# Small loads on GpSimd's queue, and score products of two heads issued in turns

**Profile.** One profiled execution on the slowest core, in us unless ns is written; L12 is line 12 of the kernel. 1 busy time (PEld: TensorE's weight loads), 2 busy tenths in 40 slices (PEclk: granted clock), 3 DMA queues, 4 the chain that ended last, 5 costly groups with the idle time before them and its releaser, 6 DMA issues. The chain is left out here.

```text
span 2075.0 us, 28613 instructions
## 1 busy us (share of the span) xinstructions
PE 1645.9 (79%) x9586; PEld 892.1 (43%) x9586; DVE 536.2 (26%) x1317; ACT 406.8 (20%) x698; POOL 196.3 (9%) x249
## 2 busy tenths in 40 slices
PE   4899998899958887777775688988859877787784
PEld 3345554444524433333332544554545433333332
DVE  2253642254351100000000323543541100100012
ACT  1332242142221110100101321142321111010011
POOL 0033300000000000000001013201000000000001
PEclk9999998888969999999998698998969999999997
DMA  6922333382249999999995321121149999999993
GB/s 256 327 118 122 122 122 122 123 323 82 77 175 397 404 414 409 406 408 405 407 411 237 161 81 41 41 81 41 60 168 387 412 414 417 418 408 409 416 419 136
DMA packets 87677, 538.40 MB, mean 259 GB/s; under 512 B 13352, under 2 KB 14632, under 8 KB 27584
## 3 DMA queue, kind: packets, MB, share of 16 engines
q1 hardware_dynamic: 71616, 496.65, 59.2%
q0 software_dynamic: 9008, 28.35, 4.1%
q10 hardware_dynamic: 6992, 12.62, 1.6%
HBM read 511.33 MB, written 26.25 MB: 259 GB/s over the span
## 5 line engine op out<-in xcount | busy, mean ns | idle before, releaser
L613 PE MATMUL bank<-ring,featT 128*64 128x256 f32 (+1 forms) x2560 | 370.0, 435 | 98.5 <-DMA ring<-in_w_expert 70.5
L613 PEld LDWEIGHTS bank<-ring,featT 128*64 128x64 f32 x2560 | 176.6, 140 | 281.0 <-DMA ring<-in_w_expert 127.1
L613 PE MATMUL bank<-featT 128*64 128x512 f32 (+5 forms) x1248 | 251.7, 504 | 45.1 <-DVE featT L1902 23.4
L613 PE MATMUL bank<-hT,ring 128*128 128x512 f32 (+1 forms) x672 | 267.9, 557 | 18.6 <-ACT hT L1023 18.6
L1897 DVE TENSOR_TENSOR featT<-featT,bank 128x256 f32<-128x256 f32 x64 | 27.0, 421 | 860.2 <-PE bank L613 847.0
L613 PEld LDWEIGHTS bank<-hT,ring 128*128 128x128 f32 x672 | 132.2, 200 | 142.8 <-issue 127.1
L613 PEld LDWEIGHTS bank<-featT 128*64 128x64 f32 (+2 forms) x1248 | 99.9, 149 | 164.1 <-issue 76.1
L613 PE MATMUL bank<-ring,hT 128*128 128x512 f32 (+1 forms) x256 | 103.6, 559 | 0.0
L613 PE MATMUL bank<-scratch,featT 128*64 128x256 f32 x512 | 65.6, 401 | 40.0 <-DMA scratch<-in_w_expert 39.0
L613 PE MATMUL bank<-featT,ring 128*128 128x512 f32 (+1 forms) x256 | 91.2, 503 | 4.0 <-ACTq L1113 2.2
L613 PE MATMUL bank<-mats,sq 128*128 128x1 f32 (+1 forms) x376 | 59.6, 285 | 40.6 <-SPq L542 27.7
(11 more groups left out here) (226 smaller groups left out, 1684.3 us busy)
## 6 DMA issues: line engine op xcount, KB each, us to landing
ring<-in_w_expert SPq DMA_DIRECT2D x192, 1024.0 KB, 28.2
featT<-in_w_expert SPq DMA_DIRECT2D x96, 1024.0 KB, 28.6
ring<-in_w_mod SPq DMA_DIRECT2D x48, 1024.0 KB, 8.1
vtok<-in_w_expert SPq DMA_DIRECT2D x32, 1024.0 KB, 27.0
Wst<-in_w_expert SPq DMA_DIRECT2D x32, 1024.0 KB, 27.9
scratch<-in_w_expert SPq DMA_DIRECT2D x32, 1024.0 KB, 28.4
ring<-in_w_in SPq DMA_DIRECT2D x28, 1024.0 KB, 6.8
y_rows<-zeros POOLq DMA_DIRECT2D x1, 12288.0 KB, 48.7
```

The costliest lines, as they stand in the source:

```text
L613: return pe.matmul(out, lhsT, rhs, start=start, stop=stop, skip_group_check=True, **kw)
```

**Old kernel.**

| what | value |
|---|---|
| median of the runs | 2076.61 us |
| the profiled execution's own time | 2076.79 us |
| its span in the profile | 2075.0 us |
| granted TensorE clock, mean | 0.926 |
| TensorE busy | 1645.9 us (79%) |
| VectorE busy | 536.2 us (26%) |
| ScalarE busy | 406.8 us (20%) |
| GpSimd busy | 196.3 us (9%) |
| HBM traffic over the span | 259 GB/s |

**Reference program.**

```python
# per layer (the last layer needs outputs for the latent tokens only)
mod = silu(c) @ w_mod + b_mod                     # shift, scale, gate
h   = modulate(rms_norm(x, norm1_g), sh1, sc1)    # also for the context
p   = split(h @ w_in)
# retention, 4 heads of 64: decayed q k^T, forward and backward, times v
# HGRN2, 4 heads of 64: chunked gated recurrence
# GQA, 4 query heads of 64 over 2 key/value heads:
s = einsum('bqhgd,bshd->bhgqs', q, k) * d ** -0.5
o = einsum('bhgqs,bshd->bqhgd', softmax(s), v)
# differential attention, 4 heads, two maps of width 32:
w = softmax(s0) - lam * softmax(s1); o = w @ v
x = x + g1 * (concat(o_ret, o_gqa, o_hg, o_df) @ w_out)
x = x + g2 * routed_moe(modulate(rms_norm(x, norm2_g), sh2, sc2))  # 32 experts, top 2
```

**Modification.** It has four parts. The sixteen small loads go from SyncE's queue to GpSimd's, behind the arrival of x, and the engines wait for the loads' own semaphores where SyncE passed a signal on. The first modulation product stands between the first and the second half of the square sums. In retention, the products of a pair's two heads, which lie in rows 0 to 63 and 64 to 127, are issued in turns. In both attentions a pair's two heads now alternate tile by tile, and the scores of two (head, tile) pairs are issued together at every second step; GQA's pairs are now heads 0 and 2, 1 and 3, whose keys lie in different halves, and the rows of w_out are reordered for it. Some side items move to other steps.

```diff
-        mods = [4, 5, 10, 11, 17, 18, 23] + [GQA_SLOT + x for x in (0, 4, 6, 8, 10, 12, 14, 16)] + ...
+        mods = [4, 5, 10, 11, 17, 18, 23] + [GQA_SLOT + x for x in (0, 6, 8, 10, 12, 14, 15, 16)] + ...
...
 def softmax_pair(L, n):
     tts = token_tiles(L)
-    return n // len(tts), tts[n % len(tts)]
+    j, of_pair = divmod(n, 2 * len(tts))
+    return j, of_pair % 2, tts[of_pair // 2]
...
 def scores_at(L, step):
     pairs = HEADS * len(token_tiles(L))
-    return [n for n in ([0, 1] if step == 0 else [step + 1]) if n < pairs]
+    if step == 0:
+        return [0, 1]
+    return [step + 1, step + 2] if step % 2 and step + 2 < pairs else []
...
             load_dense(sp, 0, 0, RING)
-            for dst, src in small:
-                sp.dma_start(dst, src).then_inc(sem("small_in"), 16)
-            sp.wait_ge(sem("first_in"), 16 * len(first))
-            sp.sem_inc(sem("first_ready"), 1)
-            sp.wait_ge(sem("small_in"), 16 * len(small))
-            sp.sem_inc(sem("small_ready"), 1)
...
                 if L == 0:
-                    pe.wait_ge(sem("first_ready"), 1)
+                    pe.wait_ge(sem("first_in"), 16 * FIRST_LOADS)
...
+                    for k in range(KD):
+                        ins = square_sum(ps, "ss1", k, 0)
+                        if k == 3:
+                            pe.wait_ge(sem("cc_silu"), 1)
+                            modulation(0, 0)
...
                 def attention(mixer):
...
+                        scores = []
                         for pair in scores_at(L, step):
-                            h, i = softmax_pair(L, pair)
+                            for m in range(MAPS[mixer]):
+                                scores.append((begin(L, "s", mixer, m, pair), pair, m))
+                        for ps, pair, m in scores:
+                            j2, hh, i = softmax_pair(L, pair)
                             keys = TOK if i >= 2 else SEG
-                            for m in range(MAPS[mixer]):
-                                if mixer == "gqa":
-                                    r0, width, fq, fk = HD * (h // 2), HD, GQ + h % 2, GK
-                                else:
-                                    r0, width, fq, fk = HD * (h % 2) + 32 * m, 32, DQ + h // 2, DK + h // 2
...
+                            if mixer == "gqa":
+                                r0, width, fq, fk = HD * hh, HD, GQ + j2, GK
+                            else:
+                                r0, width, fq, fk = HD * hh + 32 * m, 32, DQ + j2, DK + j2
...
                 for j in range(2):
-                    for hh in range(2):
-                        r = slice(HD * hh, HD * hh + HD)
-                        for part in ([0] if 0 in segs else []) + [1, 2]:
...
+                    for part in ([0] if 0 in segs else []) + [1, 2]:
+                        heads = [begin(L, "rs", 2 * j + hh, part) for hh in range(2)]
...
+                        for s in range(2):
+                            for hh in range(2):
+                                r = slice(HD * hh, HD * hh + HD)
+                                last[hh] = mm(heads[hh][:, s * SEG:(s + 1) * SEG], featT[r, RK + j, s0 + s * P:s0 + s * P + P],
+                                              featT[r, RQ + j, t0:t0 + SEG], True, True)
...
         def _(pool):
...
+            pool.wait_ge(sem("x_in"), 16)
+            for dst, src in small:
+                pool.dma_start(dst, src).then_inc(sem("small_in"), 16)
             pool.wait_ge(sem("mean_sq"), 1)
             did(pool.tensor_tensor(inv_rms[:, 0, :, :], mean_sq[:, 0, :, :], minus_half[:, :, :], ALU.pow), sem("inv_rms"))
-            pool.wait_ge(sem("small_ready"), 1)
+            pool.wait_ge(sem("small_in"), 16 * SMALL_LOADS)
```

More of the change, by code:

```diff
@@ L51 @@
 MOD_FIRST = 4
+FIRST_LOADS, SMALL_LOADS = 4, 16
 MOD_LATER = [(0, u) for u in range(MOD_FIRST, 12)] + [(1, u) for u in range(12)]
@@ L139, in side_items @@
         late = [19, 20, 21, 22] + [GQA_SLOT + x for x in (1, 3, 5, 7)]
-        mods = [4, 5, 10, 11, 17, 18, 23] + [GQA_SLOT + x for x in (0, 4, 6, 8, 10, 12, 14, 16)] + [df + x for x in (0, 1, 3, 5, 6)]
+        mods = [4, 5, 10, 11, 17, 18, 23] + [GQA_SLOT + x for x in (0, 6, 8, 10, 12, 14, 15, 16)] + [df + x for x in (0, 1, 3, 5, 6)]
         gss = 8
@@ L147, in side_items @@
         slots[slot].append(item)
-    done = {item[1]: slot for slot, item in zip(hg + late, PROJ_BESIDE) if item[0] == "feat"}
     for i in range(3):
@@ L154, in side_items @@
         slots[(14 if L == 0 else 15) + n].append(("rope", f))
[L155 to L159, removed]
+    for f, x in zip(ROPED[7:], (4, 6, 8, 10) if L == 0 else (3, 5, 7, 8)):
+        slots[GQA_SLOT + x].append(("rope", f))
+    for x, (a, b) in enumerate([(1, 3), (2, 4), (4, 6), (5, 7)] if L == 0 else [(1, 3), (1, 4), (2, 5), (3, 5)]):
+        slots[GQA_SLOT + a].append(("oss", x))
+        slots[GQA_SLOT + b].append(("osb", x))
     for slot, lu in zip(mods, MOD_LATER):
@@ L234, in plan_jobs @@
         segs, tts = segments(L), token_tiles(L)
-        jobs.append((L, "ss1"))
+        if L:
+            jobs.append((L, "ss1"))
         if L == 0:
-            for u in range(MOD_FIRST):
-                jobs += [(0, "mod", u)] + ([(0, "modT", u - 1)] if u else [(0, "ss1b")])
-            jobs.append((0, "modT", MOD_FIRST - 1))
+            jobs += [(0, "ss1"), (0, "mod", 0), (0, "mod", 1), (0, "modT", 0), (0, "ss1b"), (0, "mod", 2), (0, "modT", 1),
+                     (0, "mod", 3), (0, "modT", 2), (0, "modT", 3)]
         else:
@@ L248, in plan_jobs @@
         for j in range(2):
-            for hh in range(2):
-                jobs += [(L, "rs", 2 * j + hh, part) for part in ([0] if 0 in segs else []) + [1, 2]]
-                jobs += side_jobs(L, RET_SLOT + 2 * j + hh)
+            jobs += [(L, "rs", 2 * j + hh, part) for part in ([0] if 0 in segs else []) + [1, 2] for hh in range(2)]
+            jobs += side_jobs(L, RET_SLOT + 2 * j) + side_jobs(L, RET_SLOT + 2 * j + 1)
             jobs += [(L, "pv", "ret", j)]
@@ L522, in _ @@
                      (norm1[:, :, :], A["norm1"])]
[L523 to L533, removed]
             for dst, src, name in early:
@@ L675, in _ @@
                 if L == 0:
-                    pe.wait_ge(sem("first_ready"), 1)
-                mean_squares("ss1", 0)
+                    pe.wait_ge(sem("first_in"), 16 * FIRST_LOADS)
                 if L:
+                    mean_squares("ss1", 0)
                     spread((L, "ss1b"), (L, "ss1"), 1, 0)
[L680 to L685, removed]
-                        else:
-                            spread((0, "ss1b"), (0, "ss1"), 1, 0)
-                    mod_turn(0, MOD_FIRST - 1)
-                    pe.wait_ge(sem("small_ready"), 1)
+                else:
+                    ps = begin(0, "ss1")
+                    for k in range(KD):
[3 more added lines that the diff above has]
+                            modulation(0, 0)
+                    end(ins, (0, "ss1"))
+                    modulation(0, 1)
+                    mod_turn(0, 0)
+                    spread((0, "ss1b"), (0, "ss1"), 1, 0)
+                    modulation(0, 2)
+                    mod_turn(0, 1)
+                    modulation(0, 3)
+                    mod_turn(0, 2)
+                    mod_turn(0, 3)
+                    pe.wait_ge(sem("small_in"), 16 * SMALL_LOADS)
                 pe.wait_ge(sem("h_ready"), L * PER_LAYER["h_ready"] + KD)
@@ L731, in value_product @@
                             for hh in range(2):
-                                vh = j if mixer == "gqa" else 2 * j + hh
+                                vh = hh if mixer == "gqa" else 2 * j + hh
                                 vc = VCOL[mixer] + HD * vh
@@ L789, in attention @@
                     for step, (made, _, turned, j) in enumerate(softmax_steps(L, mixer)):
+                        scores = []
                         for pair in scores_at(L, step):
-                            h, i = softmax_pair(L, pair)
+                            for m in range(MAPS[mixer]):
+                                scores.append((begin(L, "s", mixer, m, pair), pair, m))
+                        for ps, pair, m in scores:
+                            j2, hh, i = softmax_pair(L, pair)
                             keys = TOK if i >= 2 else SEG
-                            for m in range(MAPS[mixer]):
-                                if mixer == "gqa":
-                                    r0, width, fq, fk = HD * (h // 2), HD, GQ + h % 2, GK
-                                else:
-                                    r0, width, fq, fk = HD * (h % 2) + 32 * m, 32, DQ + h // 2, DK + h // 2
[L798 to L801, removed]
+                            if mixer == "gqa":
+                                r0, width, fq, fk = HD * hh, HD, GQ + j2, GK
+                            else:
+                                r0, width, fq, fk = HD * hh + 32 * m, 32, DQ + j2, DK + j2
```

(55 more changed lines are left out.)

**Forecast.** TensorE was taken to set both the start and the scores, with expert loops bound by weight loads. 2076.6 - 15 (start) - 13 (scores) = 2048.6 us; predicted 2048, with 2032 to 2064 holding it 8 times in 10.

**After the run.** Run time stayed within half a per cent, up by 0.37%.

The changed kernel took 2082.83 us in the median (20 runs, 2078.32 to 2089.57), the kernel before 2075.19 us (20 runs): a ratio of 1.0037, 95% interval 1.0023 to 1.0051. It is slower by 0.4%, where 2048 us had been forecast. The profiled execution took 2079.86 us.

A forecast was written before the change was run, and what follows sets the result against it.

The forecast's parts named there:

- The chain up to the first projection moves by 16.3 us, counted as 15.: Start: loads' own semaphores and small loads on GpSimd's queue bring the first projection (66.04) forward 16.3 us, 15 after weight waits.
- Products in different row halves overlap; a third of the scores, 21 us, goes.: Retention and attention scores, near 40 us in layer 0, about 25 in layer 1: overlap saves TensorE about 21 us.
- Part of it falls into waits; 13 us stay.: Scores, both layers: waits for VectorE's and ScalarE's softmax and for dense weights take part of 21 us, leaving 13.
- What the dense stage saves reaches the end.: Expert loops, bound by weight loads, start only when the dense stage hands over, so its saving should reach the end.
- The other side: TensorE runs at a lower clock and gives the score gain back, 2084 us.: Late small loads delay first projections; lower clock through both attentions outweighs score gain: about 2084 us; slower by over 0.3%: 0.03.

**Why the prediction was wrong.**

**The outcome.** The change was forecast at 2048 us and measured at 2082.83 us, 0.4% slower than before. The main cause is where the paired scores stand in a step of attention. They come first, four at once (in GQA two), and wait for PSUM banks that the softmax still holds, while ready work stands behind them. With the same paired scores moved behind the transposes, the value product and the side item of the step, and nothing else altered, the kernel took 2039.92 us, 42.9 us less. In the traces 33.8 us of that is idle time of TensorE in the attention stretches, and 8.2 us is the same products done faster there, at a slightly higher granted clock.

**The mechanism.** Jobs take the eight banks in turn, so a job waits for the reader of the job eight places back. In the second half of differential attention a step held two score jobs, a transpose and an output product before the change: four jobs, so a pair's scores reused banks of the pair two places back in the order, whose exponential belonged to the step before. Now two steps hold four scores, two transposes and two output products, again eight jobs, and the four scores of pairs s+1 and s+2 reuse the banks of s-1 and s. Pair s is exponentiated only in this very step, after VectorE has added the last output product and taken its maxima. TensorE stood idle for part of that round trip, 1.7 to 3.8 us, seven times in layer 0, with transposes and output products stuck behind it. Its waits for the exponentials' release grew from 1.4 to 19.5 us there, from 0.8 to 12.2 us in the differential attention of layer 1, from 3.0 to 10.1 us in the GQA of layer 0, and from nothing to 9.4 us in that of layer 1. With one pair at a time in differential attention alone, the first of these fell to 1.8 us and the kernel took 2057.4 us; with one pair at a time in both attentions it took 2044.08 us. With two pairs placed last in the step, their banks reach back as far (pairs 10 and 11 take banks of 8 and 9 either way), but the wait is 0.9 us.

The Trainium skill, "TensorEngine Tiling (Array Packing)", section "Gotcha 1: PSUM Pressure", says that "Row tiling increases PSUM pressure", as different row tiles write to different banks. The traces here agree only for the scores placed first in the step, where four banks claimed at once brought the 19.5 us of waits; placed last, four at once brought 0.9 us.

**Step by step.**

- "The chain up to the first projection moves by 16.3 us, counted as 15." TensorE did start 16.7 us sooner, but the first projection came only 11.3 us sooner. The kernel before with nothing but the new start (small loads on GpSimd's queue, the loads' own semaphores, the modulation product inside the square sums) took 2065.7 us, 10.0 us less. The term was too large. Of the four modulation products the first took 3.64 us before and after. The other three took 1.92 us each before, at a granted clock of 1.00, and 3.62, 3.49 and 3.06 us after, at 0.52, 0.53 and 0.61, near the lower of the two levels (1.2 and 2.4 GHz). Waits for modulation weights grew from 0.4 to 3.0 us. The second half of the square sums gave some of this back (3.99 us, where all of them took 13.81 us before).
- "Products in different row halves overlap; a third of the scores, 21 us, goes." Right in kind and too low in size: nearly half went. The group of products that holds the scores fell from 251.7 to 218.1 us, 33.6 us. The Trainium skill, "TensorE: Matmul & The Clock Gate", section "Measured speedup vs the span model", has 3.07 times for four row tiles. Here four 32-row products of 512 columns took 1.16 us where two took 1.13 us before and one of 64 rows 1.12 us. If one of 32 rows alone took 1.12 us too, which no run shows, that would be 3.9 times by estimate, more than the page has.
- "Part of it falls into waits; 13 us stay." This is the step that failed, and it turned the sign. Waits for the softmax and for dense weights were put at 8 of the 21 us. That the paired jobs claim banks the softmax still holds, and hold up the transposes behind them, was not in the sum, though it can be counted from the list of jobs. Over the four attention stretches the waits for the exponentials' release grew from 5.2 to 51.2 us, more than the 33.6 us of products saved. By the measured times everything beside the start costs about 17.6 us instead of giving 13.
- "What the dense stage saves reaches the end." This held in the main: the expert loops take nearly the same time in both kernels (538.3 and 537.7 us in layer 0, 521.75 and 521.2 us in layer 1). With the new start alone, a first projection 13.8 us sooner became 8.4 us less span in the same execution.
- "The other side: TensorE runs at a lower clock and gives the score gain back, 2084 us." The time is nearly this one, but by luck, as the reason isn't. The granted clock fell in the differential stretches (from 0.86 to 0.83 in layer 0, from 0.96 to 0.90 in layer 1) but rose in the GQA of layer 0 (from 0.85 to 0.89). TensorE's busy time grew in none of them, while the waits in the first alone were 18.1 us longer. The lower clock can have eaten a saving in layer 1, where the busy time stayed at 38.3 us. The small loads were not late: the last was issued by 18.3 us and landed 20.8 us after the start of its issue, by about 38.5 us, well before the first projection at 54.72 us.

**What even the best variant says of pairing.** One pair at a time took 2044.08 us, two at a time placed last 2039.92 us, with ratios whose intervals overlap (0.9822 to 0.9868 and 0.9796 to 0.9848), though the four runs of each do not (2042.72 to 2045.36 and 2036.01 to 2042.38 us). So a small gain is likely, and its size is uncertain. Pairing the attention scores took 18.5 us off the group that holds the scores (235.8 to 217.3 us) and, by the medians, about 4 us off the kernel. For the differential stretch of layer 0, which was even longer with pairing (95.52 against 91.82 us, at a clock of 0.87 against 0.94), the traces show no gain at all: TensorE was busy for 85.70 against 86.11 us, and transposes waited 5.6 us for VectorE.

The rest of the way, from the 2065.7 us of the new start alone to 2044.08 us, comes with the alternating head order, the moved side items and retention, which no run separated. Over half of it is in the GQA of layer 0, which took 114.96 us with the new start alone and 102.54 us here. Its wait for modulation weights was 4.9 us and is 1.1 us, and TensorE was busy for 7.7 us less, at a granted clock of 0.92 against 0.85. What raised the clock is open.

**What stays open.** Alternating the heads in retention was not tried by itself, but part of its effect can be read. In layer 0 TensorE was busy for 36.8 to 37.1 us in the four traces with alternating heads, and for 41.9 to 42.1 us in the two without; its waits for VectorE were 8.1 against 4.2 us. So 3.9 us of the 5 us saved went into waits, and the stretch was only about 1 us shorter (44.87 to 45.15 against 46.13 to 46.27 us). In layer 1 the stretch took 36.70 us after the change and 32.99 before, with waits for VectorE of 11.0 against 6.8 us and a granted clock of 0.86 against 1.00; with the new start alone, whose retention is the old one, it took 39.24 us at 0.84. So whether retention gains in layer 1 stays open. Nor were the three parts of the new start tried apart, or claiming the paired scores' banks one by one where they stand first.

**What to carry to other kernels.**

Before batching independent products, count the banks: find the job that last used each bank the batch will claim, and ask when in the pipeline its reader runs. If that is the present step, put the batch at the end of the step, so that TensorE, which here took its jobs in the order of the program, does its ready work before it waits. Here the place alone was worth 42.9 us, and issuing two pairs together about 4 us over one at a time, barely clear of the spread of the runs. A signal passed on by an engine that has more loads to issue arrives only after them. Waiting on the loads' own semaphores, together with the small loads on GpSimd's queue and the modulation product inside the square sums, gave 10 us.

**What the runs showed of the hardware.**

- SyncE's issue of sixteen small loads behind 8.5 MB of earlier ones (x, constants, six modulation units) took from 7.26 to 27.58 us, with single issues of 6.21 and 2.11 us. GpSimd issued the same sixteen between 9.52 and 18.26 us, at 0.57 to 0.74 us each, a stretch in which the DMA engines were as busy (a share of 1.03, and 0.99 in SyncE's). One of them, from SyncE before and from GpSimd after:

```profile
10.42 6.21 SPq L540 DMA_DIRECT2D Wst<-in_k_levels  x1
```

```profile
12.39 0.58 POOL L1249 DMA_DIRECT2D Wst<-in_k_levels  x1
```

- Two 64-row products side by side cost what one does: 24 records of 64x256 in 2.86 us, where 12 took 2.85 us. So did four 32-row ones of 512 columns, 1.16 us, where two took 1.13 us.
- The granted clock over the start was 0.95 before. The five kernels with the new start had 0.79, 0.79, 0.80, 0.83 and 0.92, the last in the kernel with the scores placed last. All five start with the same instructions, so the lower clock is not a fixed price of them.
- In the kernel before, the first modulation product took 3.64 us at a granted clock of 1.00, and a like one that began 4.9 us later took 1.92 us at the same 1.00. There the granted clock of a stretch did not by itself tell how long a product took.
